# Mixture-of-experts step on TensorE: one program line with seven branch pairs in place of four written-out variants

**Profiler page.** One profiled execution on the slowest core, in us unless ns is written; L12 is line 12 of the kernel. 1 busy time (PEld: TensorE's weight loads), 2 busy tenths in 40 slices (PEclk: granted clock), 3 DMA queues, 4 the chain that ended last, 5 costly groups with the idle time before them and its releaser, 6 DMA issues.

```text
span 1330.7 us, 20238 instructions
## 1 busy us (share of the span) xinstructions
PE 1176.6 (88%) x6178; PEld 764.8 (57%) x6179; DVE 701.7 (53%) x1425; ACT 433.7 (33%) x771; POOL 9.7 (1%) x30
## 2 busy tenths in 40 slices
PE   5999999998589699999699999999949878999983
PEld 2796555578364355555379755567926434455543
DVE  5364877664722244444556387777472333234455
ACT  2424555442331122222252355544133211122223
POOL 1000000000000000000000000000000000000000
PEclk9799999999699899999789999999969988999996
DMA  8743654444256689999674265443424888889931
GB/s 312 224 131 102 236 183 173 163 136 151 69 216 237 246 317 424 422 422 421 247 247 127 73 235 182 178 166 129 156 98 141 320 320 303 335 298 415 422 162 48
DMA packets 101995, 305.55 MB, mean 230 GB/s; under 512 B 7136, under 2 KB 47824, under 8 KB 77328
## 3 DMA queue, kind: packets, MB, share of 16 engines
q1 hardware_dynamic: 99248, 301.62, 61.2%
q10 hardware_dynamic: 2528, 2.50, 0.6%
q0 software_dynamic: 128, 0.26, 0.1%
HBM read 302.53 MB, written 1.84 MB: 229 GB/s over the span
## 4 chain that ended last, share of the span: by engine, by line
PE 80%; DVE 7%; issue 6%; ACT 4%; DMA 1%; ACTq 0%; DVEq 0%; SPq 0%
PE ps L596 15%; PE ps L735 14%; PE ps L628 10%; PE ps L599 6%; PE ps L721 5%; PE ps L652 4%; PE ps L756 3%; PE ps L757 3%; PE ps L758 3%; PE ps L919 3%; PE ps L682 3%; PE ps L694 2%; PE ps L826 2%; PE ps L801 1%; PE ps L871 1%
## 5 line engine op out<-in xcount | busy, mean ns | idle before, releaser
L1468 DVE SCALAR_TENSOR_TENSOR nat<-ps,qT,nat 128x512 f32<-128x512 f32 x192 | 132.6, 746 | 87.3 <-PE ps L652 84.4
L735 PE MATMUL ps<-hT,ring 128*128 128x384 f32 x512 | 175.4, 497 | 0.0
L1575 DVE SCALAR_TENSOR_TENSOR conv<-ub,dw,conv 128x414 f32<-128x414 f32 x240 | 136.7, 646 | 0.0
L735 PEld LDWEIGHTS ps<-hT,ring 128*128 128x128 f32 x512 | 96.4, 193 | 67.3 <-issue 8.8
L596 PE MATMUL ps<-ring,xgT 128*64 128x256 f32 x896 | 107.1, 393 | 12.5 <-issue 12.5
L596 PE MATMUL ps<-odd,xgT 128*64 128x256 f32 x832 | 97.9, 388 | 6.4 <-issue 6.4
L596 PEld LDWEIGHTS ps<-ring,xgT 128*64 128x64 f32 x896 | 68.5, 141 | 53.3 <-issue 29.0
L596 PEld LDWEIGHTS ps<-odd,xgT 128*64 128x64 f32 x832 | 64.1, 140 | 42.3 <-issue 20.7
L1449 DVE TENSOR_TENSOR hid<-silu,ps 128x256 f32<-128x256 f32 (+1 forms) x32 | 14.8, 463 | 124.8 <-PE ps L596 79.1
L1460 DVE TENSOR_TENSOR orow_hi<-ps,orow_hi 64x512 fp32r<-64x512 f32 x54 | 37.2, 689 | 81.8 <-ACT orow_hi L1084 80.9
L652 PE MATMUL ps<-orow_hi,ownT 128*128 128x512 f32 x192 | 73.5, 467 | 7.3 <-DVE orow_hi L1460 4.5
(11 more groups left out here) (261 smaller groups left out, 1908.0 us busy)
## 6 DMA issues: line engine op xcount, KB each, us to landing
ring<-in_w_ada SPq DMA_DIRECT2D x48, 1024.0 KB, 8.1
odd<-in_w_e_up SPq DMA_DIRECT2D x32, 1024.0 KB, 9.5
ring<-in_w_e_gate SPq DMA_DIRECT2D x32, 1024.0 KB, 7.1
odd<-in_w_e_gate SPq DMA_DIRECT2D x32, 1024.0 KB, 9.1
ring<-in_w_e_up SPq DMA_DIRECT2D x32, 1024.0 KB, 7.8
ring<-in_w_e_down SPq DMA_DIRECT2D x32, 1024.0 KB, 8.0
odd<-in_w_e_down SPq DMA_DIRECT2D x32, 1024.0 KB, 8.6
ring<-in_w_in SPq DMA_DIRECT2D x30, 1024.0 KB, 6.1
```

The source lines that it names most:

```text
L735: last = pe.matmul(ps[:, b, 0:T], ring[c % SLOTS][:, o:o + P], rhs(k), start=(k == 0), stop=(k == k_tiles - 1))
L1468: dve.scalar_tensor_tensor(sums, ps[:, b, :], weight[:, t, bass.ds(at, 1)], sums, ALU.mult, ALU.add).then_inc(fr[b], 1)
L1575: dve.scalar_tensor_tensor(conv[:, i, :], src, w, conv[:, i, :], ALU.mult, ALU.add).then_inc(tapped, 1)
```

**Starting point.**

- median of 3 runs: 1325.61 us (1322.96 to 1332.37)
- the profiled execution's own time: 1332.29 us
- its span: 1330.7 us
- mean granted clock of TensorE: 0.938
- busy: TensorE (PE), VectorE, ScalarE: 1176.6 us (88%), 701.7 us (53%), 433.7 us (33%)
- weights moved: 302.53 MB read, 229 GB/s over the span
- experts of layer 1 (about 380 to 640 us): full: 1 and 3; narrow: the others
- experts of layer 2 (about 1015 to 1290 us): full: 0, 6 and 7; narrow: the others

**Task.**

```python
def moe(h, w_router, router_bias, w_gate, w_up, w_down):
    t = h.reshape(B * L, D)                       # 384 x 1024
    scores = jax.nn.sigmoid((t @ w_router).astype(jnp.float32))
    ...                                           # the best of 4 groups, top 2 experts in it
    w = w / jnp.sum(w, axis=-1, keepdims=True)
    combine = jnp.einsum('tk,tke->te', w, jax.nn.one_hot(eidx, N_EXPERTS, dtype=jnp.float32))
    hid = jax.nn.silu(jnp.einsum('td,edf->tef', t, w_gate)) * jnp.einsum('td,edf->tef', t, w_up)
    hid = hid * combine.astype(hid.dtype)[..., None]
    return jnp.einsum('tef,efd->td', hid, w_down).reshape(B, L, D)
```

**Change tried.**

`by_width` is taken apart into `width_of`, which reads the width, and `either`, which branches on a width already in a register. TensorE's expert reads both widths first and then writes each of its steps with an `either` of its own around it: one on the expert's own width around the two products, the transposes of `hid` and `down`, one on the width in front around each of the three sums. The transposes of `own` are the same for both widths and stand outside. ScalarE, VectorE and SyncE are not touched, and neither is the order of matmuls and waits on the way that is taken.

```diff
-        def by_width(eng, e, step):
+        def width_of(eng, e):
-            narrow = eng.value_load(narrow_e[0:1, bass.ds(e, 1)], min_val=0, max_val=1)
+            return eng.value_load(narrow_e[0:1, bass.ds(e, 1)], min_val=0, max_val=1)
+
+        def either(eng, narrow, step):
             with eng.If(narrow > 0):
                 step(True)
             with eng.Else():
                 step(False)
             eng.nop()
+
+        def by_width(eng, e, step):
+            either(eng, width_of(eng, e), step)
...
-                    def whole(small, small_before):
-                        products(0, 2, small)
-                        sums(0, small_before)
-                        products(1, 3, small)
-                        sums(1, small_before)
-                        turn_own()
-                        turn_hid(small)
-                        sums(2, small_before)
-                        down(small)
-                    if alone:
-                        by_width(pe, e, lambda small: whole(small, None))
-                    else:
-                        by_width(pe, e, lambda small: by_width(pe, before_e, lambda small_before: whole(small, small_before)))
+                    width = width_of(pe, e)
+                    width_before = None if alone else width_of(pe, before_e)
+                    def sums_of_before(t):
+                        if not alone:
+                            either(pe, width_before, lambda small_before: sums(t, small_before))
+                    either(pe, width, lambda small: products(0, 2, small))
+                    sums_of_before(0)
+                    either(pe, width, lambda small: products(1, 3, small))
+                    sums_of_before(1)
+                    turn_own()
+                    either(pe, width, turn_hid)
+                    sums_of_before(2)
+                    either(pe, width, down)
```

**Outcome.** Run time went down by 2.9%.

The changed kernel took 1290.42 us in the median of four runs (1288.94 to 1294.32), the kernel before 1328.99 us beside it (four runs, 1322.96 to 1335.97). The ratio is 0.9713, with a 95% interval from 0.9655 to 0.977: 38.6 us or 2.9% faster, where 40.2 us were forecast. Predicted were 1285 us with a range of 1278 to 1306; the kernel before itself came out 3.4 us slower here than in the median that the forecast was taken from. The span of the profiled execution fell from 1330.7 to 1289.2 us.

A forecast was written before the change was run, and what follows sets the result against it. TensorE's chain was taken as the bound, with instruction-fetch stalls after long jumps. Idle time 32.45 plus slow products 10.81 gave 43.3 us, less 3.1 us for added pairs: 40.2 us gained, 1285 us predicted, range 1278 to 1306.

The forecast's parts named there:

- The idle time: Between one expert's down product and the next's first product: five waits for instruction fetches after long jumps go, 32.45 us.
- The slow products: First products behind four of the stalls, run at the lower clock, return to normal length: 10.81 us gained.
- The pairs: Seven branch pairs per expert instead of two; two between transposes of `hid` and `down` add 0.1 us per expert, 3.1 us.
- 43.3 us: Gain before added cost: idle time of 32.45 us plus slow products of 10.81 us.
- The 0.65 us of idle sequencer: Between transposes of `hid` and `down`: sequencer time waiting for `hidT`, covering all but 0.1 us of two pairs' 0.75 us.
- The cover elsewhere: Between products and their sums: sequencer 2.2 us ahead of the array, so two pairs of 0.75 us cost nothing.
- The weights: Late in layer 1: weight transfers move forward with TensorE, so the last expert's margin stays near 4 us.
- The last rival: Loop not kept in instruction memory, fetching at each jump back: 47.5 us of waits, 7.3 us slower net, 1333 us; chance 0.03.
- Branch times: Records of 65 to 188 ns make a narrow-way pair about 0.37 us of sequencer time, against 0.16 us by the skill.

The follow-up runs named there:

- the empty pair: Changed kernel plus one empty branch pair per expert: 1303.56 us in front of the sums for block 2, 1290.90 us in front of those for block 0.
- The kernels with gaps: Changed kernel with 301, 533, 681 or 1400 never-reached instructions behind each expert: 1313.36, 1539.53, 1347.88, 1607.36 us; kernel before with 201 behind each loop expert: 1680.63 us.
- 533 instructions: Changed kernel with 533 never-reached instructions and one more branch behind each expert: 1539.53 us, ratio 1.1597 to the kernel before.
- 1400 instructions: Changed kernel with 1400 never-reached instructions and one more branch behind each expert: 1607.36 us, ratio 1.2099 to the kernel before.
- 681: Changed kernel with 681 never-reached instructions and one more branch behind each expert: 1347.88 us, ratio 1.0102 to the kernel before.
- 301 instructions: Changed kernel with 301 never-reached instructions and one more branch behind each expert: 1313.36 us, ratio 0.9891 to the kernel before.

**Why the prediction was right, point by point.**

- **The idle time, 32.45 us.** All five pieces are gone. The kernel with the first two experts written out brings back the two matching pieces to within 0.03 us.
- **The slow products, 10.81 us.** Gone, with the granted clock at its upper level. The lengths are 7.07, 7.06, 3.45 and 3.45 us where 7.08 and 3.45 us were taken.
- **The pairs.** Right in place, too small in size. From the first product of a layer to the end of its last `down`, layer 1 went from 259.55 to 241.60 us and layer 2 from 273.77 to 253.05 us (starts 381.27 and 1016.18 us and ends 640.82 and 1289.95 us in the chain of before, 381.38 and 995.33, 622.98 and 1248.38 us in that of after): 38.7 us. Of the 43.3 us that leaves 4.6 us of added cost, 0.15 us per expert and not 0.1. All of it lies in the place that was named: the stretch from `hid` to `down` grew by 4.74 us over the 32 experts (41.45 to 46.19 us). The mis-sized term is not the length of a pair. In the records of the changed kernel the time from the start of a pair's first branch record to the record behind the pair is 0.35 or 0.36 us at 40 of 45 pairs of the narrow way at this place, so two pairs are 0.70 us and not 0.75. What was left out is what the sequencer does behind the pairs: `hidT` is written at 550.87 us and `down` starts at 551.36, 0.49 us later; in the kernel before it is 0.34 us (542.77 to 543.12). In between lie these records (L625 the register in front of the wait for `hidT`, L631 the wait for the weights):

```profile
L625 PEldq FUSED_REGOPS  x1: 41/41/41, 550.9 to 550.9; - x1
...
L631 PEldq FUSED_REGOPS  x1: 92/92/92, 551.2 to 551.2; - x1
```

  In the kernel before the register of L618 was set while the sequencer waited for `hidT`; now L625 comes when `hidT` is there, and it and the gap behind it are 0.1 us. The record of L631 takes 92 ns where that of L624 took 51. The 0.65 us of idle sequencer that were to cover two pairs were used up, and TensorE hardly waits for `hidT` any more: 3.6 us in all. Before (waits of PE) it was

```profile
PE ps L628 <- ACT hidT L1074: 10.7, 27, 1.0
```

- **The cover elsewhere.** Shown by the empty pair: nothing that could be measured between the first product and its sums.
- **The weights.** The transfers moved forward with TensorE. In the changed kernel the last expert's first piece is issued at 584.16 us and lands 20.0 us later, 5.2 us before its product at 609.38 us; it was 4.1 us. The issue as the view of DMA issues has it, KB of each and us to landing:

```profile
odd<-in_w_e_gate SPq DMA_DIRECT2D x2, 1024.0 KB, 20.0
```

- **The last rival** was waved off with a reason that held only by luck. That q8 was still while the old loop went round showed that this loop was kept, not that any loop would be. The kernels with gaps show the limit. They also show that the rival's 3.39 us for each wait, 47.5 us in all, was at the low end: loops that are not kept cost 250 to 350 us here, with three or four far jumps waiting per round, up to 7.9 us a record, and with the clock down behind them (0.74 in the 7.3 us of products behind the 13.5 us stall at 500.17 us with 533 instructions). These loops have longer and more far jumps than the one the rival spoke of, so its own price was not measured.
- **Branch times.** The records stay at 65 to 430 ns with a median of 169, and the empty pair at 0.30 to 0.36 us per expert agrees with them. The Trainium skill, Advanced Engine Details and Errata, section Control Flow Timing, gives 51 and 108 ns; the pair measured here is twice the 0.16 us that an estimate from these figures gives.

**What to carry to other kernels.**

Code that is written out once per case is paid at the jumps between the cases: look for branch records of several microseconds and instruction packets beside them, and count what a loop walks on in pieces of 256 instructions, with the piece behind each. Short branch pairs cost nothing where the sequencer is ahead of the array and about 0.35 us each where both wait for another engine, so put them under a product, not into a chain of hand-overs. Make a loop smaller before it reaches the limit: 201 instructions more behind each expert cost 350 us here, nine times what the change gained.

**What the runs showed of the hardware that I had not expected.**

- TensorE's instruction memory has an edge, and it is steep. The kernel before needs 7 pieces a round and runs at 1330 us; with 201 never-executed instructions behind each expert of the loop it needs 9 and takes 1681 us.
- Which piece is dropped is open. An estimate from the programs, with seven pieces held, the piece behind fetched along and the oldest dropped, gives 183 and 162 packets for 1400 instructions and for the kernel before with its gap (183 and 163 were seen), but 166 for 533 and 84 for 681 (146 and 78 were seen). So the rule is near that, and not just that. By it the kernel that needs 8 pieces would miss in some rounds and not in others, as it does, though not in the same ones.
- Where a jump over a body (L968) waits, its branch record is 2.0 to 7.9 us long: the shortest is 2.03 us, with 301 instructions, the longest 7.92 us, with 533. What sets the length between these was not tested.
